# Moving the key scores of the router to the PSUM bank of the transposed queries

## The diff under test

The key scores are written to bank 1 of `ps_r` (columns 256 to 511), beside the transposed queries, and ScalarE reads them there. The queries have bank 0 to themselves. TensorE's wait for `sc_out` of the head before moves from ahead of the query matmuls to ahead of the transposes, behind the wait for `q_out`. The number of waits, matmuls and copies stays as it was.

```
 ScalarE, head(H):
-                    a(sc[:, :, :], ps_r[:, 0, 256:512], ACT.Copy).then_inc(s["sc_out"], 1)
+                    a(sc[:, :, :], ps_r[:, 1, 256:512], ACT.Copy).then_inc(s["sc_out"], 1)

 TensorE:
                 def head_q(H, h):
-                    if not isinstance(H, int) or H:
-                        hold(pe, s["sc_out"], H)
                     for kc in range(KC):
                         mm = nc.tensor.matmul(ps_r[:, 0, 0:256], hT[:, kc, :], wq[:, kc, bass.ds(h * 256, 256)],
                                               start=(kc == 0), stop=(kc == KC - 1))
...
                 def head_qT(H):
                     hold(pe, s["q_out"], H + 1)
+                    if not isinstance(H, int) or H:
+                        hold(pe, s["sc_out"], H)
                     for k in range(2):
                         last = nc.tensor.transpose(ps_r[:, 1, k * P:(k + 1) * P], q[:, k, :], e[:, :])
...
                 def head_scores(H):
                     hold(pe, s["qt_out"], H + 1)
                     for k in range(2):
-                        mm = nc.tensor.matmul(ps_r[:, 0, 256 + k * PK:256 + (k + 1) * PK], qT[:, k, :], subT[:, k, :], start=True, stop=True)
+                        mm = nc.tensor.matmul(ps_r[:, 1, 256 + k * PK:256 + (k + 1) * PK], qT[:, k, :], subT[:, k, :], start=True, stop=True)
```

## What the kernel has to compute

```
def block(xb):                                    # xb: tokens x 1024
    q = (xb @ wq).reshape(PEER_BLOCK, 8, 2, 128)  # 8 heads, two half queries of 128
    s = einsum('thpd,pkd->thpk', q, subkeys)      # key scores, 2 x 128 per head
    s1, i1 = top_k(s[:, :, 0], 16);  s2, i2 = top_k(s[:, :, 1], 16)
    cand = s1[..., :, None] + s2[..., None, :]    # 256 candidates
    top_s, sel = top_k(cand, 16)
    idx = take_along_axis(i1 * 128 + i2, sel)     # 16 of 16384 experts for each token and head
    g = softmax(top_s)
    act = gelu(einsum('thkd,td->thk', u_tab[idx], xb))
    return einsum('thkd,thk->td', v_tab[idx], g * act)
```

## The kernel as it stood

| what | value |
| --- | --- |
| median of three runs | 2360.61 us (2357.73 to 2371.1) |
| the profiled execution, its own time | 2363.29 us |
| its span, first to last instruction | 2361.6 us |
| granted TensorE clock, mean | 0.863 |
| PE busy | 1784.2 us (76%) |
| VectorE busy | 1206.1 us (51%) |
| GpSimd busy | 1088.3 us (46%) |
| ScalarE busy | 512.3 us (22%) |
| HBM read | 694.72 MB |

### One profiled run, no edit

The page is one execution under the profiler, slowest core; times in us unless marked ns, Lnnn a source line. Parts: engine busy times, 40 slices in busy tenths (PEclk is TensorE's granted clock), DMA queues, the critical chain, the costliest instruction groups (busy, mean ns, idle before and its releaser), DMA issues.

```text
span 2361.6 us, 22167 instructions
## 1 busy us (share of the span) xinstructions
PE 1784.2 (76%) x4939; PEld 871.1 (37%) x4939; DVE 1206.1 (51%) x3154; ACT 512.3 (22%) x1265; POOL 1088.3 (46%) x1308
## 2 busy tenths in 40 slices
PE   6989889797467676767677667777766777778766
PEld 2434455253323333333333333333333333444422
DVE  2222232213645655546555544656554577867773
ACT  1212223111111222212222211221221132322231
POOL 2000000000365655656566565666655566666554
PEclk8989999876688888988888898878888898899889
DMA  7866636332999898999898898999989999998877
GB/s 276 321 231 237 213 137 241 120 108 68 345 363 332 321 329 312 351 343 351 315 333 327 322 346 325 346 326 328 332 323 334 330 359 336 359 350 324 327 293 278
DMA packets 228617, 703.41 MB, mean 298 GB/s; under 512 B 22910, under 2 KB 40416, under 8 KB 228529
## 3 DMA queue, kind: packets, MB, share of 16 engines
q0 software_dynamic: 156672, 570.49, 65.6%
q1 hardware_dynamic: 71560, 131.03, 16.0%
q10 hardware_dynamic: 312, 1.07, 0.1%
HBM read 694.72 MB, written 8.25 MB: 298 GB/s over the span
## 4 chain that ended last, share of the span: by engine, by line
issue 27%; DVE 26%; another core or an unknown queue 6%; PE 5%; ACT 5%; DMA 3%; DVEq 1%; POOL 1%; ACTq 0%; SPq 0%; POOLq 0%
DVE u_rows L1701 14%; PE ps_y L1906 4%; DMA u_rows<-in_peer_u_dram,u_idx 2%; ACT wt_diag L1624 2%; DVE key_scores_w L1712 1%; DVE top_i L1714 1%; DVE top_i L1715 1%; DVEq L57 1%; DVE top L1713 1%; DVE top L1711 1%; ACT L1649 1%; DVE cand_w L1712 1%; DVE one_hot L1737 1%; DVE one_hot L1741 1%
## 5 line engine op out<-in xcount | busy, mean ns | idle before, releaser
L1906 PE MATMUL ps_y<-v_rows,wt_diag 128*128 128x512 f32 x2176 | 1094.2, 659 | 195.8 <-ACT wt_diag L1624 122.9
L1906 PEld LDWEIGHTS ps_y<-v_rows,wt_diag 128*128 128x128 f32 x2176 | 452.4, 214 | 763.3 <-issue 730.5
L1542 POOL DMA_INDIRECT u_rows<-in_peer_u_dram,u_idx x544 | 519.8, 956 | 409.7 <-DVE dots L1701 173.7
L1701 DVE CUSTOM_DVE_ANT_0 u_rows<-u_rows,ps_h_cur 128x1024 f32<-128x1024 f32 x544 | 633.8, 1217 | 90.0 <-DMA u_rows<-in_peer_u_dram,u_idx 67.6
L1542 POOL DMA_INDIRECT v_rows<-in_peer_v_dram,v_idx x544 | 511.1, 939 | 235.5 <-issue 159.6
L1711 DVE MAX8 top<-key_scores 128x8 f32<-128x128 f32 x80 | 22.8, 285 | 444.0 <-issue 263.3
L370 PE MATMUL ps_z<-w_stream,hT 128*128 128x512 f32 (+5 forms) x560 | 233.8, 573 | 16.7 <-DVE hT L529 16.7
L1890 PE MATMUL ps_r<-ident,q 128*128 128x128 f32 x80 | 23.7, 393 | 256.1 <-ACT q L1609 237.4
L625 POOL TENSOR_TENSOR z_cc_ch<-z_cc_ch 128x256 f32<-128x256 f32 (+1 forms) x5 | 3.6, 723 | 376.0 <-DVE z_cc_ch L566 376.0
L1882 PE MATMUL ps_r<-wq,hT_next 128*128 128x256 f32 (+1 forms) x640 | 157.8, 403 | 23.4 <-issue 14.4
L1624 ACT ACTIVATE wt_diag<-ident,wts 128x128 f32<-128x128 f32 x544 | 166.3, 388 | 38.3 <-DVE wts L1707 20.7
(11 more groups left out here) (372 smaller groups left out, 1339.2 us busy)
## 6 DMA issues: line engine op xcount, KB each, us to landing
w_stream<-in_w_in_dram SPq DMA_DIRECT2D x25, 2048.0 KB, 7.9
w_stream<-in_ada_w_dram SPq DMA_DIRECT2D x12, 2048.0 KB, 13.0
u_rows<-in_peer_u_dram,u_idx POOLq DMA_INDIRECT x544
v_rows<-in_peer_v_dram,v_idx POOLq DMA_INDIRECT x544
wq<-in_peer_wq_dram SPq DMA_DIRECT2D x4, 2048.0 KB, 18.3
w_stream<-in_w_in_dram SPq DMA_DIRECT2D x5, 1568.0 KB, 7.9
w_stream<-in_w_in_dram SPq DMA_DIRECT2D x5, 1536.0 KB, 6.4
w_out<-in_w_out_dram SPq DMA_DIRECT2D x1, 4096.0 KB, 18.4
```

Of the source, the lines that this page charges most:

```text
L1542: g.indirect_dma_start(rows[:, j, :], None, table, bass.IndirectOffsetOnAxis(where[:, j:j + 1], 0))\
L1701: v.tensor_tensor_reduce(u_rows[:, j, :], u_rows[:, j, :], h_cur[:, :], 1.0, 0.0, ALU.mult, ALU.add, dots[:, par, j:j + 1]).then_inc(s["u_ ...
L1906: mm = nc.tensor.matmul(ps_y[:, c * 512:(c + 1) * 512], diag[:, par, j, :], v_rows[:, j, c * 512:(c + 1) * 512], start=(first and j == 0), ...
```

## A guess before measuring

It took a chain of waits as the bound, nearly every head ending with VectorE awaiting scores. Terms 2.2, 0.65 and below 0.1 us made 2.9 us: 2366.2 us profiled, 2363.5 us as median, range 2352 to 2378.

## Timing with the edit

Change in run time: +0.34%.

The changed kernel takes 2369.85 us, the median of 19 runs (2361.82 to 2381.1), against 2361.98 us for the kernel before, also 19 runs (2350.39 to 2372.15). The ratio is 1.0034, with a 95% interval of 1.0017 to 1.005: slower by 8 us, between 4 and 12. That is within the 0.5% that was called the same, in the direction that was forecast, more than the 2.9 us of the forecast, and above the 5.3 us that the forecast's sum had as its upper bound.

What follows compares the result with a forecast made beforehand.

Steps and rivals of the forecast that it cites:

- Taken away, the wait ahead of the query matmuls: PE's wait for the score copy, 1.0 us in 2 of 40 heads, both covered by slack; gain 0.
- Moved, the bank: Scores in bank 1 instead of bank 0: matmuls, copy and transposes keep their lengths; cost 0.
- The rival that the hold goes with the shared bank: The 12.26 us wait ahead of the query copy disappears with the bank change; 310 us saved, 2050 us; chance 0.03.
- The rival of the score copy on the path: Next query matmuls no longer await the score copy; 0.47 us in 37 heads, 17 us saved, 2343 us; chance 0.04.
- Added, the wait behind `q_out`: Ahead of PE's transposes, the uncovered wait costs its own processing; 2.9 us in all, bounds 0 and 5.3 us.
- I take 0.10 us: Price of one added wait ahead of the transposes in a loop; 22 heads make 2.2 us.
- upper bound of 0.15: Most one added loop wait could cost: the present gap from query copy's end to transposes, 0.15 us.
- 13 heads without loops: Heads 27 to 39: constant value, no register step, one extra 51 ns instruction; 0.05 us each, 0.65 us.
- the forecast's cover: At tile turns in two loop heads, transposes come 4.6 us after the query copy, so the added wait is hidden.
- The rival of turns of a gather: Small delays tip pairs to the next 1.27 us gather turn; all 22 pairs 28 us, 2389 us; over 12 us: chance 0.09.
- The hold as given: The 12 us wait ahead of ScalarE's query copy, 322.5 us in 31 cases, accompanies full DMA engines and stays.
- the price of that rival: Without the hold, DMA engines at 411 GB/s bound a 51 us pair at 40.8 us, saving 10.2 us in 24 pairs.

Runs made afterwards that it cites:

- The other order: Changed kernel with its two waits ahead of the transposes swapped, previous scores first, then `q_out`; ratio 1.0004 against the kernel before.
- e7_banks: Kernel before with only the bank move, its wait left ahead of the query matmuls, run once more on another occasion; ratio 1.0000.
- e5_none: Changed kernel without PE's wait for the previous scores; ratio 1.0027 against the kernel before.
- the repeated waits: Changed kernel with the wait for the previous scores six or twelve times behind `q_out`; ratios 1.0049 and 1.009 against the kernel before.
- the second (-0.2 to 10 us): The changed kernel run once more, against the kernel before; ratio 1.0021, 5 us slower.
- With six: Changed kernel with the wait for the previous scores six times behind `q_out` in place of once; ratio 1.0049 against the kernel before.
- e7_half: Kernel before with v gathers cut to half a row, three quarters of the bytes, not computing the layer; 2355.11 us in one run.
- e8_pause: Kernel before with GpSimd waiting, ahead of expert 6's u gather in each run of 16, until expert 5's has landed; ratio 1.0324.

## Afterwards

### Why the prediction was right, and where its terms were off

**Taken away, the wait ahead of the query matmuls: nothing.** As forecast. The 1.0 us row is gone, and the query copies of heads 1 and 2 are not earlier.

**Moved, the bank: nothing.** Banks alone gave 1.0000 and 1.001, with intervals that leave up to 4.5 us in the narrower one. The rival that the hold goes with the shared bank is out: 326.8 us in 31 cases with the queries alone in their bank. The rival of the score copy on the path is out with the first point.

**Added, the wait behind `q_out`: the mechanism is there, its terms were mis-sized.** The step "I take 0.10 us" measured 0.18 on average and 0.2 at the median, above the upper bound of 0.15 that I took from the gap before. That bound was no bound: the 0.15 us held one wait that had been standing ready, and a second one whose register step and processing come after the first is met adds more than the first showed. I added up the lengths of the two records, 51 and 32 ns, and took 17 ns for the spacing; from record to record it is 0.11 and 0.09 us. The other order brings the gap back to 0.53 us. In the 13 heads without loops I took 0.05 us each; the median gap there is unchanged at 0.44 us, so that term is zero, though 13 more waits of their own stand in PE's stream (243 on L55, 230 before). Heads 11 and 19, at the turn of a tile, had gaps of 4.9 and 5.0 us and now have 3.4 and 3.6, but kernels with an unchanged gap elsewhere show 3.4 to 4.9 us there as well (e7_banks 4.9 and 3.4, e5_none 3.7 and 4.8), so these heads say nothing for or against the forecast's cover. I had let the whole delay through; the repeated waits say 0.7 of it, with 0.4 to 1.0 open. By measured terms the sum is 22 x 0.18 x 0.7 = 2.8 us, against 2.9 forecast. That the two agree is luck: a price that was too low, a term of 0.65 us that is nothing, and a share that I left out cancel.

**The sum and the measurement.** The wait's 2.8 us lie under the 4 us at which the interval of the first comparison begins, and inside that of the second (-0.2 to 10 us). The verdict of no change beyond 0.5% rests on this and holds; the 7.9 us themselves are more than the forecast's bounds of 0 to 5.3 us. What the other 2 to 5 us are is open, and so the experiments show the cause of the longer gap, but not of all of the time. The kernel without any wait came out at 1.0027 and the one with the old banks and one wait more at 0.9972, so a part that belongs to neither half, and differs from program to program, is in each of these ratios. I can't tell a shift of alignment from chance with these intervals.

**The rival of turns of a gather** is not borne out in its strong form: with 1.4 us of delay in each pair, more than a turn of 1.27 us, the time rose by 21 us and not by the 28 us and more that a turn in every pair would give, though the interval (14 to 29 us) still reaches there. With six it was 12 us, not over 30. If only some pairs tip, steps and a smooth delay give the same sum, and these times can't tell them apart.

**The hold as given.** The forecast left it in place, rightly, and said that it goes along with full DMA engines. The second part is wrong: in e7_half the hold was the same with the DMA engines at 0.83 and 275 GB/s, and in e8_pause it ended while they were at 1.01. Whether the DMA engines would bound the pair without the hold, as the price of that rival says, no run shows.

### What to carry to other kernels

A wait that is always met is free only where its sequencer has something else to wait for. In loops, put the one that is met first in front, and the one that ends last directly ahead of its instruction; with constant values look at the trace, as there this order cost 0.09 us. Price such a wait from the distance between the starts of the sequencer's records, not from their lengths and not from the present gap, and repeat it until its effect stands clear of the scatter between programs, here some 0.3%. Where one engine's idle time is much longer than any edit at hand, look for an order in which nobody needs the late result yet: one slot of lead gave 3.3% where banks gave nothing.

### What was not expected of the hardware

A wait against a register value that stands behind another one cost 0.2 us in PE's stream where a register step came with it, and 0.11 us without one and for each more, where the rows of its parts are 51 and 32 ns.

The signals of PE's query matmuls were given 6 to 15 us after their work by the record, in all 22 loop heads, and in 20 of them came together with those of the two sums behind, within 0.12 us. The copy that they release came mostly 1.5 to 1.8 us after GpSimd's last indirect gather in a run (2.4 us in e8_pause), whether the DMA engines were at 1.02 or, with half rows, at 0.83. While it lasts the sums behind are held too: GpSimd's wait for a v buffer ends with ScalarE's for the queries.

With three quarters of the bytes the kernel took 2355 us in one run, 0.4% less than the median before and as much as the fastest of the 17 runs before: with 0.90 of DMA share in the pair, the bytes were not what bounded it.
